# Moving half of a layer's memory values into the expert stage of a two-layer trunk

**Profiler page.** The page is one execution under the profiler, slowest core; times in us unless marked ns, Lnnn a source line. Parts: engine busy times, 40 slices in busy tenths (PEclk is TensorE's granted clock), DMA queues, the critical chain, the costliest instruction groups (busy, mean ns, idle before and its releaser), DMA issues.

```text
span 949.9 us, 12802 instructions
## 1 busy us (share of the span) xinstructions
PE 831.5 (88%) x5174; PEld 514.6 (54%) x5174; DVE 325.1 (34%) x797; ACT 184.6 (19%) x445; POOL 36.9 (4%) x69
## 2 busy tenths in 40 slices
PE   6999999999999798668869899999998986887777
PEld 5888545687455375244425456558746553443332
DVE  2999983112141112022212237210305221222024
ACT  4301013212122101011003426421312110100112
POOL 3200000000000000000000005400000000000000
PEclk9999999999999999899889999999999998988999
DMA  9896343543547999999999560254333799999994
GB/s 311 225 356 216 126 137 134 199 155 131 202 191 299 413 412 419 423 419 424 421 414 389 175 221 1 107 228 176 117 145 137 285 422 422 421 421 421 423 421 176
DMA packets 75413, 264.37 MB, mean 278 GB/s; under 512 B 9134, under 2 KB 34736, under 8 KB 50780
## 3 DMA queue, kind: packets, MB, share of 16 engines
q1 hardware_dynamic: 75134, 262.91, 71.7%
q10 hardware_dynamic: 222, 0.68, 0.2%
HBM read 262.53 MB, written 1.05 MB: 277 GB/s over the span
## 4 chain that ended last, share of the span: by engine, by line
PE 64%; DMA 28%; DVE 4%; ACT 1%; issue 1%; POOL 1%; SPq 1%; POOLq 0%; ACTq 0%; DVEq 0%
PE bank L1664 17%; DMA ring<-in_moe_w_up_dram 14%; DMA ring<-in_moe_w_down_dram 13%; PE bank L1652 10%; PE bank L1875 7%; PE bank L1699 6%; PE bank L1910 4%; PE bank L1855 3%; PE bank L1921 2%; PE bank L2030 2%; PE bank L1764 2%; PE bank L2003 1%; PE bank L1843 1%; PE bank L1741 1%; PE bank L2051 1%; PE bank L1636 1%
## 5 line engine op out<-in xcount | busy, mean ns | idle before, releaser
L1875 PE MATMUL bank<-ring,scratch 128*32 128x256 f32 x1840 | 135.6, 415 | 46.1 <-DMA ring<-in_moe_w_up_dram 38.8
L1875 PEld LDWEIGHTS bank<-ring,scratch 128*32 128x32 f32 x1840 | 66.8, 119 | 111.7 <-DMA ring<-in_moe_w_up_dram 52.5
L1664 PE MATMUL bank<-ring,hT 128*128 128x512 f32 x256 | 110.6, 593 | 0.0
L1910 PE MATMUL bank<-ring,scratch 128*32 128x512 f32 x512 | 68.0, 679 | 38.0 <-DMA ring<-in_moe_w_down_dram 28.8
L1236 DVE SCALAR_TENSOR_TENSOR scratch<-scratch,prmT 128x256 f32<-128x256 f32 x232 | 97.5, 505 | 0.0
L861 ACT ACTIVATE scratch<-bank 128x512 f32<-128x512 f32 (+3 forms) x82 | 42.9, 524 | 198.3 <-PE bank L1910 95.5
L1664 PEld LDWEIGHTS bank<-ring,hT 128*128 128x128 f32 x256 | 48.6, 190 | 59.6 <-issue 58.8
L1441 DVE TENSOR_TENSOR scratch<-scratch,bank 128x256 f32<-128x256 f32 x16 | 6.7, 422 | 195.6 <-ACT scratch L1017 140.8
L1855 PEld LDWEIGHTS bank<-scratch,xhat 128*128 128x128 f32 x512 | 60.5, 196 | 7.4 <-issue 6.2
L1855 PE MATMUL bank<-scratch,xhat 128*128 128x128 f32 x512 | 62.4, 281 | 1.1 <-DVE rt L1387 1.1
L1910 PEld LDWEIGHTS bank<-ring,scratch 128*32 128x32 f32 x512 | 19.2, 122 | 75.4 <-issue 68.7
(11 more groups left out here) (221 smaller groups left out, 878.6 us busy)
## 6 DMA issues: line engine op xcount, KB each, us to landing
ring<-in_moe_w_down_dram SPq DMA_DIRECT2D x64, 1024.0 KB, 17.3
ring<-in_moe_w_gate_dram SPq DMA_DIRECT2D x59, 1024.0 KB, 15.0
ring<-in_moe_w_up_dram SPq DMA_DIRECT2D x56, 1024.0 KB, 18.9
ring<-in_xa_wkv_dram SPq DMA_DIRECT2D x16, 1024.0 KB, 13.2
ring<-in_conv_w_in_dram SPq DMA_DIRECT2D x8, 1024.0 KB, 9.9
ring<-in_xa_wq_dram SPq DMA_DIRECT2D x8, 1024.0 KB, 7.0
ring<-in_xa_wo_dram SPq DMA_DIRECT2D x8, 1024.0 KB, 5.9
ring<-in_conv_w_out_dram SPq DMA_DIRECT2D x4, 1024.0 KB, 6.3
```

Of the source, the lines that this page charges most:

```text
L1664: ins = mm(b[:, :], lhsT=src[:, k, t * P:(t + 1) * P], rhs=unit(u0 + k // 4, 4, HALF)[:, k % 4, :], start=(k == 0), stop=(k == KD - 1))
L1875: ins = mm(b[e * SLOTS:(e + 1) * SLOTS, half * FF:(half + 1) * FF], lhsT=xg[:, k, q * QUAD + e, :], rhs=w[e][:, k, :], start=(half == k == ...
L1910: ins = mm(bs[f][e * SLOTS:(e + 1) * SLOTS, :], lhsT=hmidT[:, c, e * SLOTS:(e + 1) * SLOTS], rhs=w[e][:, c, f * HALF:(f + 1) * HALF], star ...
```

**Starting point.**

- time, median of 3 runs: 955.03 us (954.47 to 955.77)
- profiled execution, its own time: 951.66 us
- its span: 949.9 us
- PE busy: 831.5 us (88%)
- DVE busy: 325.1 us (34%)
- ACT busy: 184.6 us (19%)
- DMA, read from HBM: 262.53 MB
- chain that ended last: PE 64%, DMA 28%, DVE 4%

**Reference program.**

```python
# x 256x1024, mem 256x1024, all float32; layer 0: conformer convolution, layer 1: latent attention
for i in range(2):
    h = h + mix                                   # mixer of the layer
    h = h + mem_cross_attention(rms_norm(h, norm_xa[i]), rms_norm(mem, norm_mem[i]), wq, wkv, wo)
    h = h + hierarchical_moe(rms_norm(h, norm_ffn[i]), ...)
return rms_norm(h, final_norm)

def mem_cross_attention(h, mem_n, wq, wkv, wo):   # 4 heads of 256, 256 memory rows
    q = (h @ wq); k, v = split(mem_n @ wkv, 2)
    p = softmax(q k^T / 16); return (p @ v) @ wo

def hierarchical_moe(...):                        # 32 experts in 4 groups of 8, top 1 group, top 2 in it
    for e in range(32):
        y = y + combine[:, e] * ((silu(xt @ w_gate[e]) * (xt @ w_up[e])) @ w_down[e])
```

**Patch.** Key 3 of layer 1 takes the place of the value tile in the routing, and no product stands any more between scores and shares or ahead of the transposes. All three turns before the epilogue are written out; each ends with part of layer 1's products: key 0, key 1, then both token tiles of value half 1. Their four units are loaded in those turns. The shares of a head are made after the maximum of the next head. Ten products of the identity with itself, whose result nobody reads, stand ahead of the first transposes. The last home of each layer's stage is loaded once the router product is done and no longer after its transposes.

```diff
+    HOMES, UP_HOMES = (5, 8), QUAD
+    LATE = ([("key", 0)], [("key", 1)], [("value", 0), ("value", 1)])
+    LATE_UNITS = (1, 1, 2)
+    U_LATE = [U_MOE0 + len(FIRST_UNITS) - HOMES[0] + 3 * EG * (k + 1) + sum(LATE_UNITS[:k]) for k in range(3)]
+    U_XK = [[U_XK0 + j for j in range(4)], [U_LATE[0], U_LATE[1], U_XK1_2, U_XK1_3]]
+    U_XV1.append(U_LATE[2])
...
-                if l == 0:
-                    by_channel(U_XK[1][3], A["xa_wkv"][1], 256 * 3)
                 for f in range(NH):
                     k_by_p(U_XO[l] + 2 * f, A["xa_wo"][l], f)
                 if l == 0:
-                    values(1, 1)
+                    by_channel(U_XK[1][3], A["xa_wkv"][1], 256 * 3)
...
-                          10: [(4, "lg0")]},
+                          11: [(4, "lr0")]},
...
-                          8: [(5, f"xs1_{XH - 1}"), (4, f"xo1_{XH - 1}"), (6, f"xo1_{XH - 1}")], 12: [(7, "lg1")]}]
+                          8: [(5, f"xs1_{XH - 1}"), (4, f"xo1_{XH - 1}"), (6, f"xo1_{XH - 1}")], 12: [(7, "lr1")]}]
...
-                for hd in range(XH):
+                def top(hd):
                     b = wait_filled(dve, f"xs{l}_{hd}")
                     mx = stat[:, 32 + 2 * hd:34 + 2 * hd]
                     step(v.tensor_reduce(out=mx, in_=b[:, :].rearrange("p (t m) -> p t m", t=TT), axis=AX.X, op=ALU.max))
                     v.scalar_tensor_tensor(out=mx, in0=mx, scalar=-1.0, in1=scaled, op0=ALU.mult, op1=ALU.mult).then_inc(x_max_ready, 1)
-                for hd in range(XH):
+                def share(hd):
                     wait_evac(dve, f"xs{l}_{hd}")
...
+                top(0)
+                for hd in range(1, XH):
+                    top(hd)
+                    share(hd - 1)
+                share(XH - 1)
...
             prm_bank = open_bank(pe, "prm")
+            for _ in range(10):
+                mm(prm_bank[:, 0:P], lhsT=ident[:, :], rhs=ident[:, :], start=True, stop=True)
             turn_rows("n0", xhat, 0, between=lambda: turn_parameters(prm_bank))
...
-                if l == 0:
-                    keys(1, 3)
                 probs_turned(0)
...
-                if l == 0:
-                    values(1, 1, 0)
                 turn_rows(f"nf{l}", h, i, by_chunk=False, ready=lambda t: wait_evac(pe, f"xw{l}_{NH - 1}_{t}"))
...
                 if l == 0:
-                    values(1, 1, 1)
+                    keys(1, 3)
...
+                def late_value(t):
+                    b = banks[LATE_BANK]
+                    if t == 0:
+                        ready_at(pe, pl, [], ["yd1_1"])
+                    else:
+                        pe.wait_ge(late_kept, LATE_KEYS + t)
+                    for k in range(KD):
+                        if t == 0 and k % 4 == 0:
+                            wait_unit(pe, U_XV[1][1] + k // 4)
+                        ins = mm(b[:, :], lhsT=memT[1][:, k, t * P:(t + 1) * P], rhs=unit(U_XV[1][1] + k // 4, 4, HALF)[:, k % 4, :],
+                                 start=(k == 0), stop=(k == KD - 1))
+                    ins.then_inc(late_filled, 1)
...
                 def scatter(q):
                     for f in range(NH):
-                        if q and first_turn and s.late:
-                            late_key(f)
+                        if q and written and s.late and f < len(LATE[pl.turn]):
+                            kind, j = LATE[pl.turn][f]
+                            if kind == "key":
+                                late_key(j)
+                            else:
+                                late_value(j)
...
-                    run_part(Place(s, "turn", 0, repeat))
+                for k in range(s.written):
+                    run_part(Place(s, "turn", k, repeat))
                     if s.late:
-                        pe.wait_ge(late_kept, LATE_KEYS)
-                with pe.Fori(0 if s.more else 1, TURNS - 1) as turn:
-                    run_part(Place(s, "turn", turn, repeat))
+                        pe.wait_ge(late_kept, sum(len(x) for x in LATE[:k + 1]))
+                if s.written < TURNS - 1:
+                    with pe.Fori(s.written, TURNS - 1) as turn:
+                        run_part(Place(s, "turn", turn, repeat))
```

More of the change, by code:

```diff
@@ L223, in trunk @@
     U_XQ0 = U_COUT + N_COUT
[L224 to L227, removed]
+    U_XO0 = U_XQ0 + N_XQ
+    U_XK1_3 = U_XO0 + N_XO
+    U_MOE0 = U_XK1_3 + 1
+    HOMES, UP_HOMES = (5, 8), QUAD
[4 more added lines that the diff above has]
+    U_XV1.append(U_LATE[2])
     U_XV = [[U_XK0 + 4, U_XK0 + 6], U_XV1]
[L229 to L232, removed]
+    U_DOWN = U_MOE0 + 3 * E - HOMES[0] + sum(LATE_UNITS)
     U_UQ = U_DOWN + N_MLA_DOWN
@@ L310, in trunk @@
             tiles.add(f"xs{l}_{hd}", "act")
-        if l == 0:
-            tiles.add("xk1_3", "act")
         tiles.add(f"xp{l}_0", "act")
@@ L318, in trunk @@
         add_out(f"xw{l}")
-        if l == 0:
-            tiles.add("xv1_1_0", "act")
         for j in range(4):
@@ L325, in trunk @@
         if l == 0:
-            tiles.add("xv1_1_1", "act")
+            tiles.add("xk1_3", "act")
         tiles.add(f"rk{l}", "dve")
@@ L468, in trunk @@
             a.landed, a.unit0, a.first_use = unit_landed, U_MOE[l], [0] * RING
-            a.late, b.late = LATE_KEYS if l == 0 else 0, 0
+            a.late, b.late = LATE_UNITS if l == 0 else (), ()
+            a.written, b.written = TURNS - 1 if l == 0 else 1, 0
             old = [view(kv0, 0, UNIT), view(kv0, UNIT, UNIT), view(scratch, 8448, UNIT)]
@@ L566, in trunk @@
                 for q in range(2):
-                    last_tile[U_XV[l][f] + q] = f"xv{l}_{f}_{TT - 1}"
+                    last_tile[U_XV[l][f] + q] = (late_filled, 4) if l == f == 1 else f"xv{l}_{f}_{TT - 1}"
             last_of(U_XQ[l], f"xq{l}", True)
@@ L588, in trunk @@
             behind = len(FIRST_UNITS) - HOMES[l]
[L589 to L592, removed]
+            later = behind + (TURNS - 1) * GU + sum(sweeps[l][0].late)
+            parts = [("prologue", 0, FIRST_UNITS[:QUAD], 0), ("turn", 0, TURN_UNITS[in_first_turn:], behind + in_first_turn)]
+            for k in range(1, sweeps[l][0].written):
+                parts.append(("turn", k, TURN_UNITS, behind + k * GU + sum(sweeps[l][0].late[:k])))
+            parts.append(("epilogue", 0, EPILOGUE_UNITS, later))
+            for part, turn, units, u0 in parts:
                 for u, what in enumerate(units):
-                    used, count = unit_used(Place(sweeps[l][0], part, 0), what)
+                    used, count = unit_used(Place(sweeps[l][0], part, turn), what)
                     last_tile[U_MOE[l] + u0 + u] = used, count[0]
@@ L709, in _ @@
             AT_HEADS = f"mo_{H // 2 - 1}"
-            home_free = [{6: [(0, f"xo0_{XH - 1}"), (1, f"xo0_{XH - 1}"), (2, f"cout_{NH - 1}_{TT - 1}"), (3, f"xo0_{XH - 1}")],
-                          10: [(4, "lg0")]},
+            home_free = [{7: [(0, f"xo0_{XH - 1}"), (1, f"xo0_{XH - 1}"), (2, f"cout_{NH - 1}_{TT - 1}"), (3, f"xo0_{XH - 1}")],
+                          11: [(4, "lr0")]},
                          {0: [(0, AT_HEADS), (1, AT_HEADS), (2, AT_HEADS), (3, AT_HEADS)],
-                          8: [(5, f"xs1_{XH - 1}"), (4, f"xo1_{XH - 1}"), (6, f"xo1_{XH - 1}")], 12: [(7, "lg1")]}]
+                          8: [(5, f"xs1_{XH - 1}"), (4, f"xo1_{XH - 1}"), (6, f"xo1_{XH - 1}")], 12: [(7, "lr1")]}]
             def first_sweep(s):
                 in_homes = FIRST_UNITS[QUAD:] + TURN_UNITS[:len(s.homes) - UP_HOMES]
-                ring_units = ([(x, 0) for x in FIRST_UNITS[:QUAD]] + [(x, 0) for x in TURN_UNITS[len(s.homes) - UP_HOMES:-len(FIRST_UNITS)]]
-                              + [(x, 1) for x in FIRST_UNITS] + [(("key", j), 0) for j in range(s.late)]
-                              + [(x, 1) for x in TURN_UNITS[:RING]])
+                ring_units = [(x, 0) for x in FIRST_UNITS[:QUAD]]
+                for k in range(s.written):
+                    ring_units += [(x, k) for x in TURN_UNITS[len(s.homes) - UP_HOMES if k == 0 else 0:-len(FIRST_UNITS)]]
+                    ring_units += [(x, k + 1) for x in FIRST_UNITS]
+                    if s.late:
+                        ring_units += [(x, 0) for x in LATE[k][:1]]
+                    if k == TURNS - 2:
+                        ring_units += [(x, k + 1) for x in EPILOGUE_UNITS]
+                    elif k == s.written - 1:
+                        ring_units += [(x, k + 1) for x in TURN_UNITS[:RING]]
+                in_two = 0
                 for i, (what, group) in enumerate(ring_units):
+                    i += in_two
                     for home, last in home_free[s.l].get(i, []):
@@ L729, in first_sweep @@
                         continue
+                    if what[0] == "value":
+                        assert s.unit0 + i == U_XV[1][1]
+                        values(1, 1)
+                        in_two = 1
+                        continue
                     slot_free(s.unit0 + i)
@@ L733, in sweep @@
```

(42 more changed lines are left out.)

**Predicted.** It took TensorE to bound the time up to layer 0's expert stage and transfers inside it. 5.3 + 6.3 + 2.5 + 0.5 - 5.0 - 0.5 = 9.1 us of gain, so 946.0 us, range 942.5 to 950.0.

**Effect.** New time over old: 0.9965, so close to no change.

The kernel took 948.55 us (median of 19 runs, 946.54 to 953.29) against 952.73 us before (19 runs, 948.69 to 956.2): a ratio of 0.9965, 95% interval 0.9951 to 0.9979, so 3.3 us or 0.35% faster; the two medians alone lie 4.2 us apart. The forecast was 9.1 us. The profiled executions differ by 3.4 us (spans 949.9 and 946.5 us, the latter a run of 948.26 us), so they can be laid side by side.

The account below looks back on a forecast made before the run.

Parts of the forecast that it names:

- the price behind the first gather of layer 0's expert stage: Layer 0's expert stage: added transfers cost 5.0 us and TensorE coming late to transfers 0.5 us.
- Without the key product, layer 0's softmax gains 5.3 us: Layer 0's softmax: the attention product can start near 217.5 us instead of 222.87, a gain of 5.3 us.
- Without the value product behind the output projection, 6.3 us: Behind layer 0's output projection: a 7.03 us product goes, with its cover of the 0.69 us residual add; gain 6.3 us.
- The unread products at the start, 2.5 us: Kernel start: twenty unread passes bring TensorE's clock rise forward by about 5 us, worth half of it, 2.5 us.
- Two units more cost 5.0 us: Layer 0's expert stage: two more units of 1.05 MB at 421 GB/s cost 5.0 us.
- TensorE's lateness costs 0.5: Third turn, layer 0's expert stage: value products make TensorE a microsecond late to transfers with 10 us left; 0.5 us charged.
- Layer 1's softmax gains 0.5 us: Layer 1's softmax: a gain of perhaps 0.5 us.
- The other side: Last written turn: late-released value units starve the ring for 10 us, start gives nothing; about 958 us; slower given 0.03.

Follow-up runs that it names:

- the values in the second turn: Changed kernel with the two late value tiles and their units in the second turn and key 1 in the third; 946.5 us, ratio 0.9953.
- both late costs removed: Changed kernel without the two late value units' transfers and with two of eight slices of their products, read from kv0; 939.87 us, ratio 0.9875.
- the short products: Changed kernel with layer 1's two late value products cut from eight slices to two, all transfers kept; 947.18 us, ratio 0.9953.

**Why the prediction was wrong.**

The sum was 9.1 us of gain; 3.3 us was measured (ratio 0.9965, 0.9951 to 0.9979). The direction was right, and 948.55 us lies in the range of 942.5 to 950.0, but only by luck: the kernel before, at 955.03 us in the three runs that the sum started from, takes 952.73 us over 19, and from 955.03 a gain of 3.3 us ends outside the range. The size of the gain was wrong by more than half.

**The main cause.** The step that failed is the price behind the first gather of layer 0's expert stage (the gather is the products that collect the tokens of the first experts; the stage ends with the down products, those with the experts' last weights). In the profiled pair, taking the products off TensorE gained 13.2 us by that gather, where 14.1 had been forecast; over six traces it is 10.1 to 13.5, so this pair was a lucky one. The stage then gave back 8.0 us, where 5.5 had been charged, and layer 1 another 1.8, where 0.5 of gain had been put: 0.9, 2.5 and 2.3 us, the whole of the difference between 9.1 and the 3.4 of that pair. What the stage gave back has three parts, by the traces: 4.6 us for the moved values (with their transfers and three quarters of their products left out, the last down products start 218.7 us behind the first gather and not 223.4, and the kernel takes 939.87 us), 1.7 us that this kernel still has over the 217.0 of before, most of it a cost of the written-out turns, and 1.7 us for the last down products, over which the granted clock fell to 0.50 (5.34 us against 3.64). The forecast had a term for the first part only. The third part comes and goes: in three other traces with the same stage these products took 3.64, 5.22 and 5.34 us.

**Point by point.**

- *Without the key product, layer 0's softmax gains 5.3 us.* Right: from the scores to the first attention product it fell by 5.4 us. Nearly all of it is the absent product; with the shares made after all four maxima again, only about 0.5 us is lost.
- *Without the value product behind the output projection, 6.3 us.* Right: 6.1 us. The router product started 9.2 us behind the last output product before and 3.1 after.
- *The unread products at the start, 2.5 us.* Mis-sized. The scores of layer 0 started 1.8 us earlier in the profiled pair, but in the kernel with the unread products left out they also started 1.0 us earlier than before, and the first product took 8.29 us instead of 9.11. The kernel without them took 950.92 us (0.9976, 0.9955 to 0.9997), which is not told apart from the changed one. The step took one trace's slow start for a fixed cost; the same product took 7.14 to 9.06 us in the seven traces with the unread products. The Trainium skill, in "TensorE: Matmul & The Clock Gate" (The HAM clock gate), says that the number of slow products at a start varies from run to run of one kernel; these traces agree.
- *Two units more cost 5.0 us, and TensorE's lateness costs 0.5.* The sum of the two is a little above the 4.6 us measured. That the paths tie was half seen: the 14 us of products do fill the idle time, and cutting them to a quarter alone moved the last landing by nothing (223.35 us). Taking the transfers away alone moved it by 1.1 us (222.3), since the transfers then pause, at 46 GB/s for 5 us, until TensorE has released the ring slots of the last gate weights. So the 5.0 us was not the price of the transfers alone; it is that of transfers and products together.
- *Nothing was charged for writing the turns out.* This is the term that the forecast left out altogether. With layer 1's turns written out as well, and nothing else altered in that stage, its last down products started 210.2 us behind the first gather and not 208.0: 1.5 us on the transfers and 0.7 of slower products on TensorE. 16 KB instruction fetches, of about 1.05 us each, share the engines that are carrying the weights; before, layer 0's stage had none between 410 and 482 us, after there are three more, at 423, 438 and 456. Between the down and the up products of the third turn (427.61 to 457.35 us before, 414.29 to 445.51 after) the same 12 expert units took 29.7 us before and 31.2 after, and 30.95 with the transfers of the values left out, so the values are not the reason. Behind the fetch at 438 us the last of the 16 transfer engines falls back: a unit lands 3.95 us behind the one before it and not 2.49, and from then on the parts of a unit land 3.4 us apart and not 2.0. A step of 0.9 to 1.6 us stands at this fetch in every trace with written turns, in layer 1 too, and in none with the loop. That written turns cost about 1.5 us on the transfers of such a stage is shown for layer 1; that layer 0 pays the same, and that this fetch is the cause, rests on these times, since no run removed the fetch alone. The Trainium skill, in "DMA: Bandwidth & Descriptors" (Why a DMA increments its semaphore by 16 and not by 1), states that a transfer runs on up to 16 engines that finish independently and has landed with the last of them, which agrees with these landings.
- *Layer 1's softmax gains 0.5 us.* The order itself is worth about 0.5 us, as forecast, but the profiled run lost more, since the clock fell: the first attention product took 3.22 us where 1.97 stood before, and a group of 36 product instructions in the attention mixer 17.39 instead of 15.69. Both vary between traces with the same instructions there: over the seven other traces with the change the first product took 1.97 us in three and 3.21 to 3.51 in four, the group 15.69 in one and 16.78 to 18.11 in six. With one trace of the kernel before it stays open whether the change makes them likelier, so the loss belongs to no step of the change that these runs could name.
- *The other side: a ring starved for 10 us, 958 us.* No such pause: in the changed kernel the stretch from 475 to 490 us still moves 387 to 421 GB/s. A short one, 46 GB/s over 5 us, shows only with the transfers of the values left out.

**What to carry to other kernels.**

Work moved from a stage that TensorE bounds into one that the transfers bound is not free when slots are released by the same engine: price the added transfers and the added products as two paths into the last load, take the longer, and expect that removing either alone shows little (0.0 and 1.1 us here, 4.6 together). Count the code as well: writing out a loop inside a stage with saturated transfers added about 1.5 us to its transfers here. And where a filler product is taken out of a wait, the clock behind the wait may fall (in four of seven traces here), so a gain of a few microseconds needs several traces, not one.

**What had not been expected of the hardware.**

The granted clock fell in places that differ between executions of kernels with the same instructions there. With the key product gone and the shares interleaved, a wait of 1.92 us for ScalarE stands ahead of the first attention product in both layers. In layer 0 this product took 1.97 us in the changed kernel, with the values in the second turn and with both late costs removed, but 3.43, 2.75, 3.15 and 2.38 us with the short products, without their transfers, without the unread products and with layer 1 written out. With the old order of the softmax, where the wait (1.87 us) stands ahead of the transposes, it took 1.97. In layer 1 it was 1.97 us before the change, with the same 1.87 us wait ahead of the transposes, and in three of the kernels with the change, and 3.21 to 3.51 in the other five, the old order of the softmax among them. Stretches of 1 us in layer 1 of the changed kernel:

```profile
671.00:672.00 1.00, 0.00 (x0) 0.00 (x0) 0.50 (x3) 1.00 (x5) 0.00 (x0) 1.00 0.66 246
...
673.00:674.00 1.00, 1.00 (x4) 0.82 (x3) 0.00 (x0) 0.00 (x0) 0.00 (x0) 0.50 0.72 303
...
675.00:676.00 1.00, 1.00 (x5) 0.81 (x4) 0.38 (x1) 0.00 (x0) 0.00 (x0) 0.50 0.00 0
...
677.00:678.00 1.00, 1.00 (x6) 0.83 (x5) 0.00 (x0) 0.07 (x1) 0.00 (x0) 1.00 0.00 0
```

The clock column falls to 0.50 after the idle microsecond and is back at 1.00 four microseconds later, with TensorE busy meanwhile; one such spell costs 1.2 to 1.7 us. The Trainium skill, in "TensorE: Matmul & The Clock Gate" (The HAM clock gate), says that the clock has two levels, a default one and one released by activity; the column, at 1.00 or 0.50, agrees.

The pieces in which the memory weights arrive make them dearer than expert weights: in the packets of the stage, 2 KB pieces of the value units took 44.2 ns per KB and 1 KB pieces of the key units 50.1, against 39.5 for the 8 KB pieces of the experts. Spread over 16 engines the two value units are 5.65 us of transfer, where the forecast had 5.0. The Trainium skill, in "Perfetto Trace Analysis" (DMA Optimizations), says that small transfers, under 2 KB, carry a significant overhead each; the packets here agree for 1 KB and show some of it at 2 KB.
